# The second feed-forward block's seven-product down projection: four of eight operand sums moved from adding DMAs to VectorE

**Trace summary.** How to read it: one execution, slowest core, us unless ns; L and a number is a source line. 1 busy time by engine, 2 the same in 40 slices (tenths; PEclk the granted TensorE clock), 3 DMA queues, 4 the chain that set the end, 5 groups by cost and what they waited for, 6 DMA issues and landing times.

```text
span 2097.2 us, 27200 instructions
## 1 busy us (share of the span) xinstructions
PE 2025.8 (97%) x9789; PEld 1687.1 (80%) x9789; DVE 1399.7 (67%) x1990; ACT 865.1 (41%) x1251; POOL 162.5 (8%) x221
## 2 busy tenths in 40 slices
PE   4999999999999999999999999999999999999898
PEld 4888888888888888888888887787888888887677
DVE  6987777765565477667578578649766666644465
ACT  5432333332233366456456466325333333333233
POOL 6000000001210000000000000000000000023320
PEclk7999999999999999989999999999999999999999
DMA  9344444425865420110110011232332333299993
GB/s 363 99 132 130 142 135 124 120 81 205 298 218 180 140 67 21 32 31 21 33 28 26 21 31 56 86 101 91 91 87 64 89 90 89 66 251 303 234 254 108
DMA packets 200356, 248.25 MB, mean 118 GB/s; under 512 B 8021, under 2 KB 138189, under 8 KB 199501
## 3 DMA queue, kind: packets, MB, share of 16 engines
q1 hardware_dynamic: 162660, 147.13, 22.8%
q0 software_dynamic: 30624, 87.04, 15.0%
q10 hardware_dynamic: 6984, 12.86, 1.8%
HBM read 206.89 MB, written 40.11 MB: 118 GB/s over the span
## 4 chain that ended last, share of the span: by engine, by line
PE 77%; DMA 8%; DVE 7%; issue 4%; ACT 3%; POOL 1%; SPq 0%; DVEq 0%; ACTq 0%; POOLq 0%
PE ps L947 23%; PE ps L949 23%; PE ps L948 23%; DMA chain<-act_rows 3%; PE ps L1267 2%; DMA chain<-in_ffn_w_out_dram 2%; PE ps L1212 1%; PE ps L1198 1%; DMA ada_second<-in_w_ada_dram 1%; PE ps L1201 1%; DMA w_raw<-in_ffn_w_out_dram 1%; PE ps L1229 1%; PE ps L1228 1%; DMA x_rows<-in_x_dram 1%; PE ps L963 1%
## 5 line engine op out<-in xcount | busy, mean ns | idle before, releaser
L947 PE MATMUL ps<-h_hi,w_hi 128*128 128x512 f32 x720 | 292.9, 407 | 9.7 <-DVE h_lo L2103 5.6
L949 PE MATMUL ps<-h_hi,w_lo 128*128 128x512 f32 x720 | 285.8, 397 | 0.0
L948 PE MATMUL ps<-h_lo,w_hi 128*128 128x512 f32 x720 | 285.4, 396 | 0.0
L947 PE MATMUL ps<-T_hi,op_hi 128*128 128x512 f32 x640 | 249.6, 390 | 0.0
L949 PE MATMUL ps<-T_hi,op_lo 128*128 128x512 f32 x640 | 249.1, 389 | 0.0
L948 PE MATMUL ps<-T_lo,op_hi 128*128 128x512 f32 x640 | 249.1, 389 | 0.0
L1497 ACT ACTIVATE op_hi<-S_f 128x512 fp32r<-128x512 f32 x160 | 100.8, 632 | 309.7 <-PE ps L949 300.4
L947 PE MATMUL ps<-h_hi,op_hi 128*128 128x512 f32 x480 | 187.7, 391 | 2.1 <-DVE op_lo L2204 2.1
L948 PE MATMUL ps<-h_lo,op_hi 128*128 128x512 f32 x480 | 187.5, 391 | 0.0
L949 PE MATMUL ps<-h_hi,op_lo 128*128 128x512 f32 x480 | 187.3, 390 | 0.0
L947 PEld LDWEIGHTS ps<-h_hi,w_hi 128*128 128x128 f32 x720 | 138.7, 193 | 37.7 <-issue 7.3
(11 more groups left out here) (323 smaller groups left out, 3876.2 us busy)
## 6 DMA issues: line engine op xcount, KB each, us to landing
raw<-in_ffn_w_in_dram SPq DMA_DIRECT2D x44, 512.0 KB, 5.4
raw_odd<-in_ffn_w_in_dram SPq DMA_DIRECT2D x44, 512.0 KB, 5.8
act_rows<-act_out SPq DMA_DIRECT2D x44, 512.0 KB, 3.4
w_raw<-in_ffn_w_out_dram POOLq DMA_DIRECT2D x42, 512.0 KB, 4.4
ada_ring<-in_w_ada_dram POOLq DMA_DIRECT2D x32, 512.0 KB, 3.6
raw<-in_w_in_mix_dram SPq DMA_DIRECT2D x29, 512.0 KB, 3.8
ada_late<-in_w_ada_dram POOLq DMA_DIRECT2D x24, 512.0 KB, 4.4
act_raw<-act_rows SPq DMA_DIRECT2D x44, 256.0 KB, 3.1
```

The lines of the kernel that those rows point to most:

```text
L947: pe.matmul(dst, whi, mhi, start=start, stop=False)
L948: pe.matmul(dst, whi, mlo, start=False, stop=False)
L949: return pe.matmul(dst, wlo, mhi, start=False, stop=stop)
```

**Timings so far.**

| | before |
|---|---|
| median of three runs | 2097.19 us |
| the profiled execution's own time | 2098.8 us |
| its span | 2097.2 us |
| TensorE busy | 2025.8 us (97%) |
| VectorE busy | 1399.7 us (67%) |
| ScalarE busy | 865.1 us (41%) |
| GpSimd busy | 162.5 us (8%) |
| mean granted TensorE clock | 0.982 |
| adding queue (q0, software_dynamic), whole span | 87.04 MB, 15.0% of 16 engines |

**Reference program.**

```python
D_MODEL = 1024
SEQ = 1024
D_FF = 128 * ((8 * D_MODEL // 3 + 127) // 128)   # 2816
FFN_RES = 0.5

def _swiglu(h, w_in, w_out):
    gate, up = jnp.split(h @ w_in, 2, axis=-1)
    return (jax.nn.silu(gate) * up) @ w_out

def reference(...):
    ...
        h = _modulate(x, g_norm2[l], sh2, sc2)
        x = x + FFN_RES * gt2[:, None, :] * _swiglu(h, ffn2_w_in[l], ffn2_w_out[l])
    return x
```

**Modification.** In the last down projection the sums T3, T1 and T2 (moving side) and s1 (weights side) are made by VectorE, each two tiles (the last group one tile) at a time, from tiles that stand in SBUF; s3, s2, T4 and s4 stay adding DMAs, one per group. The moving quarter that T3 and T1 need is loaded once into a tile of its own, `E`, in the place of the low part of `h`, with two more ring slots behind it; T1 is made in `E`, and product 5 reads it there. The loads of B11 before product 5 are gone. The order of the plain loads and their places in the ring change, the output's staging tiles move to the place of the high part of `h`, and `V`, `C11`, `U2` change places.

```diff
         c_lvl = place("c_lvl", [P, len(LEVELS), P // 2], at=mix_at + 1024)[0]
-        out_rows = [place(f"out_rows{hf}", [P, KH, D], at=h_at + 4 * KD * S + hf * KH * 4 * D)[0] for hf in range(HALVES)]
+        out_rows = [place(f"out_rows{hf}", [P, KH, D], at=h_at + hf * KH * 4 * D)[0] for hf in range(HALVES)]
...
         ring = [ov(f"ring{r}", [P, 2, BANK], F32, a) for r, a in enumerate((64, 68, 36, 80, 48, 52, 56, 60))]
-        V, U2, C11, U3 = [place(n, [P, KH, BANK], at=h_at + 8192 * j)[0] for j, n in enumerate(("dV", "dU2", "dC11", "dU3"))]
+        V, C11, U2, U3 = [place(n, [P, KH, BANK], at=h_at + 8192 * j)[0] for j, n in enumerate(("dV", "dC11", "dU2", "dU3"))]
+        E, _ = place("E", [P, DT, BANK], at=h_at + 4 * KD * S)
+        ring += [place(f"ring{8 + r}", [P, 2, BANK], at=h_at + 4 * KD * S + 2048 * DT + 4096 * r)[0] for r in range(2)]
         PAIR_RING = [(4, 5, 6, 7, 2, 3)[t % 6] for t in range(DT)]
-        B22_RING, A22_RING, A2_RING = (0, 1, 3, 4, 5, 6), (7, 2, 0, 1, 3, 4), (5, 6, 7, 2, 0, 1)
+        B22_RING, A22_RING, A21_RING = (0, 1, 8, 9, 3, 4), (5, 6, 7, 2, 0, 1), (8, 9, 3, 4, 5, 6)
...
                 return s_down, self.down0 + KH * p + d + 1
+
+            def sum_made(self, key):
+                return s_S, self.S0 + 4 * (CF - CL) + SUMS.index(key) + 1
...
         n_groups = range(len(GROUPS))
-        PLAIN = [*((("A", g) for g in n_groups)), *(("pair", t) for t in range(6)), ("B22", 0), ("B22", 1),
-                 *(("pair", t) for t in range(6, DT)), *(("B22", g) for g in range(2, 6)),
-                 *(("A22", g) for g in n_groups), ("A2", 0), ("A2", 1),
-                 ("B11", 0), ("A2", 2), ("B11", 1), ("A2", 3), ("B11", 2), ("A2", 4), ("B11", 3), ("A2", 5), ("B11", 4),
-                 ("B11", 5), *(("B22again", g) for g in n_groups)]
-        ADDING = [*(("seven", g) for g in range(5)), ("T3", 0), ("seven", 5), *(("T3", g) for g in range(1, 6)),
-                  *(("six", g) for g in n_groups), ("S1", 0), ("S1", 1), *(("four", g) for g in n_groups),
-                  ("T1", 0), ("S1", 2), ("T1", 1), ("S1", 3), ("T1", 2), ("S1", 4), ("T1", 3), ("S1", 5), ("T1", 4), ("T1", 5)]
+        PLAIN = [*((("A", g) for g in n_groups)), *(("pair", t) for t in range(6)), ("E", 0), *(("B22", g) for g in range(4)),
+                 ("E", 1), *(("pair", t) for t in range(6, DT)), ("B22", 4), ("B22", 5), *(("A22", g) for g in n_groups),
+                 *(("A21", g) for g in range(5)), ("B22again", 0), ("A21", 5), *(("B22again", g) for g in range(1, 6))]
+        ADDING = [*(("s3", g) for g in n_groups), *(("s2", g) for g in n_groups), *(("T4", g) for g in n_groups),
+                  *(("s4", g) for g in n_groups)]
+        SUMS = [*(("T3", g) for g in range(4)), *(("T1", g) for g in range(3)), ("T3", 4), ("T3", 5), ("T2", 0), ("T1", 3),
+                ("T2", 1), ("T2", 2), ("T2", 3), ("T1", 4), ("T2", 4), ("T1", 5), ("T2", 5), *(("s1", g) for g in n_groups)]
+        E_PART = ((0, 6), (6, DT))
         plain_turn, adding_turn = {}, {}
...
+            adding_turn[key] = (s_adding[r], count[r], count[r] + 16)
             count[r] = adding_turn[key][2]
...
-                W = ring[A2_RING[g]][:, e]
+                W, X = ring[A21_RING[g]][:, e], E[:, t]
             return W, X
...
-                load(("A2", g), (group_ring(A2_RING, g), f.w2(0, 1, g)))
-
-            def load_B11(f, g):
+            def load_A21(f, g):
+                load(("A21", g), (group_ring(A21_RING, g), f.w2(0, 1, g)))
+
+            def load_E(f, e):
+                t0, t1 = E_PART[e]
+                load(("E", e), (E[:, t0:t1], f.act_dram[2 * t0:2 * t1 - 1:2, :, hi_half].rearrange("t p s -> p t s")))
+
+            def load_B22_again(f, g):
                 t0, t1 = GROUPS[g]
                 taken_by_dve(f, 4, t1 - 1)
-                load(("B11", g), (chain[:, t0:t1, 1], f.act2(0, 0, g)))
-
-            def load_B22_again(f, g):
-                t0, t1 = GROUPS[g]
-                taken_by_dve(f, 5, t1 - 1)
                 load(("B22again", g), (chain[:, t0:t1, 1], f.act2(1, 1, g)))
 
             def seven_loads(f):
...
                     load_pair(f, t)
-                taken_by_dve(f, 0, 6)
-                load_B22(f, 0)
-                load_B22(f, 1)
+                load_E(f, 0)
+                for g in range(4):
+                    load_B22(f, g)
+                load_E(f, 1)
                 for t in range(6, DT):
                     taken_by_dve(f, 1, t - 6)
                     load_pair(f, t)
-                for g in range(2, 6):
-                    taken_by_dve(f, 1, g + 3)
+                for g in range(4, 6):
+                    taken_by_dve(f, 1, g + 1)
                     load_B22(f, g)
-                for g in range(2):
-                    taken_by_dve(f, 1, 9 + g)
+                for g in range(4):
+                    taken_by_dve(f, 1, 7 + g)
                     load_A22(f, g)
-                for g in range(2, 6):
-                    taken_by_dve(f, 2, 2 * g - 3)
+                for g in range(4, 6):
+                    taken_by_dve(f, 2, 2 * g - 7)
                     load_A22(f, g)
-                for g in range(2):
-                    taken_by_dve(f, 2, 9 + g)
-                    load_A2(f, g)
                 for g in range(4):
-                    load_B11(f, g)
-                    load_A2(f, g + 2)
-                load_B11(f, 4)
-                load_B11(f, 5)
-                for g in range(6):
+                    taken_by_dve(f, 2, (5, 7, 9, 10)[g])
+                    load_A21(f, g)
+                taken_by_dve(f, 4, 1)
+                load_A21(f, 4)
+                load_B22_again(f, 0)
+                taken_by_dve(f, 4, 3)
+                load_A21(f, 5)
+                for g in range(1, 6):
                     load_B22_again(f, g)
...
-            def add_seven(f, g):
-                after_lo(f, 0, g)
-                add(("seven", g), (weights_of(g), f.w2(0, 1, g)), (moving_of(g), f.act2(0, 1, g)))
...
-            def add_T3(f, g):
-                after_load(("B22", g))
-                add(("T3", g), (ring[B22_RING[g]][:, 0:GROUPS[g][1] - GROUPS[g][0]], f.act2(0, 1, g)))
...
-            def add_six(f, g):
-                after_lo(f, 2, g)
-                add(("six", g), (weights_of(g), f.w2(1, 1, g)), (moving_of(g), f.act2(1, 1, g)))
...
-            def add_S1(f, g):
-                after_load(("A2", g))
-                add(("S1", g), (ring[A2_RING[g]][:, 0:GROUPS[g][1] - GROUPS[g][0]], f.w2(1, 1, g)))
-
             def seven_adds(f):
-                for g in range(5):
-                    add_seven(f, g)
-                add_T3(f, 0)
-                add_seven(f, 5)
-                for g in range(1, 6):
-                    add_T3(f, g)
-                for g in range(6):
-                    add_six(f, g)
-                add_S1(f, 0)
-                add_S1(f, 1)
-                for g in range(6):
-                    add_four(f, g)
-                for g in range(4):
-                    add_T1(f, g)
-                    add_S1(f, g + 2)
-                add_T1(f, 4)
-                add_T1(f, 5)
+                for g in n_groups:
+                    after_lo(f, 0, g)
+                    add(("s3", g), weights_of(g), f.w2(0, 1, g))
+                for g in n_groups:
+                    after_lo(f, 2, g)
+                    add(("s2", g), weights_of(g), f.w2(1, 1, g))
+                for g in n_groups:
+                    after_lo(f, 3, g)
+                    add(("T4", g), moving_of(g), f.act2(1, 0, g))
+                for g in n_groups:
+                    add(("s4", g), weights_of(g), f.w2(1, 0, g))
...
                     if p == 0:
                         landed(plain_turn["A", g])
                     if p == 2:
-                        landed(adding_turn["seven", g])
-                        landed(adding_turn["T3", g])
+                        landed(adding_turn["s3", g])
+                        act.wait_ge(*f.sum_made(("T3", g)))
                     if p == 3:
-                        landed(adding_turn["six", g])
+                        landed(adding_turn["s2", g])
+                        act.wait_ge(*f.sum_made(("T2", g)))
                     if p == 4:
-                        landed(adding_turn["four", g])
+                        landed(adding_turn["T4", g])
                         landed(plain_turn["A22", g])
                     if p == 5:
-                        landed(adding_turn["T1", g])
-                        landed(adding_turn["S1", g])
+                        act.wait_ge(*f.sum_made(("T1", g)))
+                        act.wait_ge(*f.sum_made(("s1", g)))
...
 
+            def add_onto(dst, src):
+                dve.tensor_tensor(dst, dst, src, ALU.add).then_inc(s_S, 1)
+
+            def make_T3(f, g):
+                t0, t1 = GROUPS[g]
+                signal, before, after = plain_turn["B22", g]
+                dve.wait_ge(signal, after)
```

(102 more changed lines are left out.)

**Forecast.** TensorE was taken as the limit only while operands arrive, with adding DMAs filling the engines. 15 us idle plus 3 us clock, less 2 us new stalls and 1 us that stays, gave 15 us gained: 2082 us, between 2076 and 2090.

**Outcome.** New time over old: 0.9905, so faster.

The changed kernel takes 2077.08 us (median of four runs, 2073.39 to 2083.2) against 2098.49 us before in the same comparison: ratio 0.9905, 95% interval 0.9882 to 0.9927. That is 20 us faster by the ratio (15 to 25 us by its interval) and 21.4 us by the two medians. The profiled execution took 2078.27 us, its span is 2076.6 us.

What follows compares the result with a forecast made beforehand.

Steps and rivals of the forecast that it cites:

- a DMA share over 1: Last down projection, three stretches from 1900 to 2050 us: DMA share over 1 in each, filled by the adding queue.
- 15 us idle: TensorE idle 1.8, 10.0 and 3.4 us in the three stretches from 1900 to 2050 us, counted as gain.
- 3 us of clock: Gain from TensorE's granted clock, averaging 0.93 and 0.97 in the last two stretches; at most 5 us, partly overlapping idleness.
- 2 us of new stalls: Given back for VectorE's order holding waits for E, B22 and A21, and for first loads that E makes longer.
- 1 us that stays: Down projection: 1 us subtracted from the summed idle and clock gain as loss that stays.
- with slack at every stage: Down projection: both queues together drop from 85% to 54% of the engines, leaving slack at each stage.
- The story given for the slow side: Products 2 and 3: VectorE waits for E and B22, low parts late, clock falls, 2103 us; slower by over 0.2%: 0.04.
- The waits of operand rounding for landed sums: Down projection: with adding cut to 4/9, 11.5 MB, these waits should nearly go.
- VectorE's 27 us of sums: Down projection: 24 sums, 20 at about 1.22 us and four at about 0.69 us, fit VectorE on average.
- The stage named as tightest: Product 3: nine sums (10 us) join 14 us of low parts and 3 us of evictions against some 30 us of TensorE.

Runs made afterwards that it cites:

- the run that never stalled: The kernel before, with every adding DMA of the down projection turned into a plain copy, additions left out: 2071.98 us, ratio 0.9874.

**Why the prediction was right, and which of its terms were off.**

**The main cause.** The last down projection became 17.5 us shorter because five of nine sets of adding DMAs left the DMA engines. The adding DMAs had kept the sixteen DMA engines full, and every byte of them was needed by a product soon to come, so TensorE's operands came late. Before, 26 MB of adds took 56.6% of the engines from 1840 to 2090 us; with the five sets gone it is 11.5 MB and 26.2%, and ScalarE, which rounds the operands, waits 12 us for landings instead of 106. With all adds of the old projection turned into plain copies, bytes, waits and order kept and the additions left out, their share was 28.7%, TensorE did not idle and the kernel took 2071.98 us (ratio 0.9874, 0.9851 to 0.9897): with the engines' time that adding takes gone, the chain of waits cost nothing. An adding transfer took 56.6 / 28.7 = 1.97 times the engine time of a copy of the same bytes; packet size is hardly the reason, as plain loads in packets of the adds' size (24.82 MB in 12986 packets) took 28.7% too. The Trainium skill, page "DMA: Bandwidth & Descriptors", section "Rules for kernel authors", says that an accumulate reads its destination and writes it later; an extra pass over the data agrees with that factor, though no run here looks inside the engine.

**Full engines as such are not the cause.** The prediction pointed at a DMA share over 1 in the stretches where TensorE idled. With 8.9 MB of extra transfers that nobody reads put into the later part of the new kernel, the share was 1.11 from 1950 to 2000 us and TensorE was busy all of it; the projection took 222.4 us, and 221.4 without them. With another 5.8 MB put ahead, where the new kernel loads B22 (the quarter of the activations to which VectorE's first sum adds E), E and the pairs (weights and activations of the second product), VectorE waited 25.81 us for B22, the projection took 250.4 us and the kernel 2105.72 us; some 5 us of that, an estimate, are a later wait for the extra transfers themselves (7.11 us of VectorE's time, 3.4 us idle on TensorE and 1.7 us of clock). The cost is in needed transfers that land late. In these runs it took both, full engines and needed sums among what fills them: the loss went with the engines' time cut and the waits kept, and from 1950 us on it stayed away with the engines full and the sums made by VectorE. One other order of the adds did not help: the old kernel with the six s4 adds behind the six T4 adds took 2098.49 us (ratio 1.0004), its gap moved from 1980 to 2010 us. The Trainium skill, page "DMA: Bandwidth & Descriptors", section "Issuing engines are not separate DMA queues", says that transfers started by any engine share the sixteen and interleave; the 25.81 us wait for a load of SyncE's beside GpSimd's extra adds, 10.05 us without them, agrees.

**The gain, term by term.** The forecast was 15 us idle plus 3 us of clock, less 2 us of new stalls and 1 us that stays, 15 us in all and 2082 us, between 2076 and 2090. Measured were 2077.08 us, near the fast end. The projection, from its first to its last low by high matmul, went from 238.9 to 221.4 us: 17.5 us. The rest of the 20.6 us between the two profiled spans is nearly all an earlier start of the projection (1847.9 against 1850.6 us), in code that did not change; over all profiled runs the start scatters from 1847.9 to 1851.7 us. Two terms were too small, by 6.3 and 3.8 us, and as one adds and the other takes away, only 2.5 us of error are left in the gain. That closeness is luck:

- What could be won. Against the run that never stalled (214.6 us) the old projection lost 238.9 - 214.6 = 24.3 us, not 18. I counted idle time from 1900 us only (15.2 us), and left out 1.2 us from 1850 to 1900 us, 2 of up to 5.1 us of low clock, and some 3 us that stand in neither figure.
- What the change gives back. I allowed 2 us for new stalls and 1 us that stays; the new projection still loses 221.4 - 214.6 = 6.8 us. VectorE takes its instructions in order and waits 10.05 us for B22 before its first sum, TensorE idles 4.0 us, and the low clock behind that accounts for the rest (at most 3.4 us). With the first four sums three steps later, and two pairs loaded ahead of E's second part, the projection took 215.7 us and the kernel 2071.72 us, so nearly all of it goes with this one stop. The two moves were not tried apart.

**The step that failed.** The prediction had the two queues together fall from 85% to 54% of the engines, "with slack at every stage": an average read as if it held everywhere. They did fall so, but from 1850 to 1900 us the share is still 1.04. The plain loads alone take 77.4% there instead of 53.6%, since E (1536 and 1280 KB) and four B22 groups (512 KB each) are loaded beside the pairs. The story given for the slow side, VectorE waiting before a sum for E and B22 behind a crowded queue while low parts come late, did happen; it cost about 6 us and not the 21 us that the prediction set between its forecast and its slow case of 2103 us.

**What held.** The waits of operand rounding for landed sums were to nearly go, and did: 106 us before, 12 us after. VectorE's 27 us of sums fit: with each cut to one column the projection took 221.0 us instead of 221.4. The stage named as tightest, the third of the seven products with nine sums, has TensorE all busy.

**What to carry to other kernels.**

An adding DMA like these (512 KB each) took 1.97 times the engine time of a copy: count it at twice its bytes when asking whether the DMA engines keep up, and count by stage. Where the sources already stand in SBUF and VectorE has gaps, let it add. A full DMA share cost nothing here where the needed transfers still landed in time, so look for who waits for a landing, not for the share. When a wait for a load goes into an engine's in-order stream, put it after the work that others need from that engine: here three steps later, together with two loads moved ahead, were worth 5.7 us.

**What the runs showed that was not expected.**

Fifty microseconds with a DMA share of 1.11 left TensorE wholly busy, in both runs with extra transfers. And the old projection lost more than its idle time and its clock show: of 24.3 us the windows from 1850 to 2050 us show 16.4 us idle and at most 5.1 us of clock (0.30, 0.04 and 0.17 of three ten-microsecond windows); the remaining 2.8 us or more stand in no such figure and were not pursued. In the new projection, which stopped once, the two figures (4.0 us and at most 3.4 us) cover the 6.8 us that it lost.
